# FFN's fourth chunk split ahead of a tile's squares, output projection's first chunk split by halves, last pre-norm's sum inside the first chunk

### What is the reference?

```python
def squared_relu_mlp(h, w1, w2):                      # layers 0 and 1, D_FF = 4096
    return jnp.square(jax.nn.relu(h @ w1)) @ w2
...
y = merged @ w_out                                    # merged: the two gated branches, added
x = x + y
h = rms_norm_2(x, ffn_norm)
x = x + (silu(h @ w_gate) * (h @ w_up)) @ w_down      # D_FF_2 = 2816
```

### What does the change do?

Three places change. In the first block of each squared-ReLU FFN, ScalarE makes the high part of the fourth chunk ahead of the second tile's two squares and no longer behind them. The output projection's first chunk has its high part and its rest made in two halves of 1024 columns, on ScalarE and GpSimd, and TensorE waits for the first half at k = 0 and for the second at k = 4. The ones-matmul of the last pre-norm goes from the middle of the second gated chunk's second token half to k = 6 of the first chunk's second token half, and ScalarE makes the root from it ahead of the third gated chunk's high part, which it made first before.

```diff
--- before.py
+++ after.py
@@ -307,6 +307,7 @@
         root_ready, root_read = sem("root_ready"), sem("root_read")
         split_hi, split_done = sem("split_hi"), sem("split_done")
         first_hi, first_lo, squares_added = sem("first_hi"), sem("first_lo"), sem("squares_added")
+        out_hi, out_lo = sem("out_hi"), sem("out_lo")
         gate_ready, taps_done, conv_ready = sem("gate_ready"), sem("taps_done"), sem("conv_ready")
         diag_ready, pe_taps_done, products_scaled, products_added = map(
             sem, ("diag_ready", "pe_taps_done", "products_scaled", "products_added"))
@@ -524,8 +525,23 @@
                 shift(j)
             rest(DT + 1)
 
-            for c, n in runs(DT + 2, N_CHUNK, [c + i for c in LAST for i in (0, 3)] + [START["uq"] + 1]):
+            def out_rest():
+                c = START["w_out"]
+                p = c % 2
+                pool.wait_ge(out_hi, 1)
+                pool.wait_ge(chunk_done, c - 1)
+                pool.tensor_tensor(wlo[:, p, 0:CW // 2], wraw[:, p, 0:CW // 2], whi[:, p, 0:CW // 2],
+                                   ALU.subtract).then_inc(out_lo, 1)
+                pool.wait_ge(hi_ready, c + 1)
+                pool.tensor_tensor(wlo[:, p, CW // 2:CW], wraw[:, p, CW // 2:CW], whi[:, p, CW // 2:CW],
+                                   ALU.subtract).then_inc(lo_ready, 1)
+
+            for c, n in runs(DT + 2, N_CHUNK, [c + i for c in LAST for i in (0, 3)] +
+                             [START["uq"] + 1, START["w_out"], START["w_out"] + 1]):
                 if c in BY_DVE:
+                    continue
+                if c == START["w_out"]:
+                    out_rest()
                     continue
                 if n > 3:
                     with pool.Fori(0, n // 2) as h:
@@ -776,14 +792,17 @@
                     for j in range(n):
                         c = c0 + j
                         p = c % 2
+                        first = isinstance(b, int) and b == 0
                         if j < 4:
                             emptied(act, c, b * 4)
+                            if first and j == 1:
+                                head(c + 2)
                             if not isinstance(b, int) or 4 * b + j >= 2:
                                 act.wait_ge(hidden_ready, b * 4 + (16 * layer + j - 1))
                             t = Z[:, 2 * p:2 * p + 2, :]
                             act.activation(hh[:, 2 * j:2 * j + 2, :], t, ACT.Square)
                             act.activation(Z[:, 4 + 2 * p:6 + 2 * p, :], t, ACT.Square).then_inc(hidden_sq, 1)
-                        if not (isinstance(b, int) and b == 0 and j == 0):
+                        if not (first and j < 2):
                             head(c + 2, b * 4)
 
                 head(c0 + 2)
@@ -1066,6 +1085,13 @@
                 head(c + 2)
 
 
+            def out_weights():
+                c = START["w_out"]
+                p = c % 2
+                act.wait_ge(raw_loaded[p], 16 * (c // 2 + 1))
+                act.activation(whi[:, p, 0:CW // 2], wraw[:, p, 0:CW // 2], ACT.Copy).then_inc(out_hi, 1)
+                act.activation(whi[:, p, CW // 2:CW], wraw[:, p, CW // 2:CW], ACT.Copy).then_inc(hi_ready, 1)
+
             merge_gates(0)
             for i in range(DN_H):
                 act.wait_ge(gated_ready, i + 1)
@@ -1076,8 +1102,10 @@
             for m in range(4):
                 c = START["dn"] + m
                 multiplied(act, c)
-                if m < 3:
+                if m < 2:
                     head(c + 2)
+                if m == 2:
+                    out_weights()
                 act.wait_ge(merged_ready, m + 1)
                 act.activation(xh[:, 2 * m:2 * m + 2, :], ps[:, pair(c):pair(c) + 2, :], ACT.Copy).then_inc(merged_hi, 1)
                 if m == 3:
@@ -1122,8 +1150,8 @@
                 pre_square(3, TOK[1])
 
             out_boundary()
+            pre_root_of(OUT)
             head(START["ffn_2"] + 2)
-            pre_root_of(OUT)
             for c0, n, k0 in gated_blocks():
                 for j in range(n):
                     c = c0 + j
@@ -2531,7 +2559,16 @@
             for m in range(4):
                 project(START["dn"] + m, hh, hl, k_tiles=4, k0=4, need=operand("dn") if m == 0 else None)
             c = START["w_out"]
-            project(c, xh, xl, need=lambda k: emptied(pe, START["dn"] + k // 2))
+
+            def out_need(k):
+                emptied(pe, START["dn"] + k // 2)
+                if k == 0:
+                    pe.wait_ge(out_lo, 1)
+                if k == DT // 2:
+                    pe.wait_ge(lo_ready, c + 1)
+
+            pe.wait_ge(pair_free[c % 2], c // 2)
+            project(c, xh, xl, need=out_need, start=False)
             project(c + 1, xh, xl)
             project_half(c + 2, 0, xh, xl)
             project_half(c + 3, 0, xh, xl)
@@ -2544,8 +2581,9 @@
 
             _, _, lo_sem, base = pre_norms(OUT)[0]
             for half in range(2):
-                project_half(c + 4, half, xh, xl, need=lambda k: pe.wait_ge(lo_sem, base + DT * half + k + 1))
-                project_half(c + 5, half, xh, xl, midway=((1, 0), pre_sums) if half else None)
+                project_half(c + 4, half, xh, xl, need=lambda k: pe.wait_ge(lo_sem, base + DT * half + k + 1),
+                             midway=((0, 6), pre_sums) if half else None)
+                project_half(c + 5, half, xh, xl)
             for c0, n, k0 in gated_blocks():
                 for j in range(0 if k0 else 2, n):
                     project(c0 + j, xh, xl)
```

### Where does the old version spend its time?

How to read it: one execution, slowest core, us unless ns; L and a number is a source line. 1 busy time by engine, 2 the same in 40 slices (tenths; PEclk the granted TensorE clock), 3 DMA queues, 4 the chain that set the end, 5 groups by cost and what they waited for, 6 DMA issues and landing times.

```text
span 2003.7 us, 25096 instructions
## 1 busy us (share of the span) xinstructions
PE 1938.9 (97%) x9954; PEld 1607.0 (80%) x9954; DVE 829.8 (41%) x1371; ACT 765.0 (38%) x1127; POOL 669.5 (33%) x203
## 2 busy tenths in 40 slices
PE   5998999999999999999999999999999999999999
PEld 4764978888897768888888887778888797888887
DVE  5897721111266364512111386755552342212122
ACT  5565432222345452523232356753434333212221
POOL 2783043444401400243444213221112304444442
PEclk9999999999999999999999999999999999999999
DMA  4211342222221301322222221111112322222222
GB/s 165 85 43 54 87 124 84 105 84 105 86 89 48 121 1 43 107 104 87 102 105 84 106 75 64 64 49 57 43 63 96 114 86 84 105 89 101 105 79 90
DMA packets 30247, 169.41 MB, mean 85 GB/s; under 512 B 3619, under 2 KB 5956, under 8 KB 13252
## 3 DMA queue, kind: packets, MB, share of 16 engines
q1 hardware_dynamic: 30148, 168.00, 23.8%
HBM read 162.22 MB, written 5.77 MB: 84 GB/s over the span
## 4 chain that ended last, share of the span: by engine, by line
PE 87%; DVE 6%; ACT 3%; POOL 2%; DMA 1%; issue 1%; SPq 0%; POOLq 0%; DVEq 0%; ACTq 0%
PE ps L1979 58%; PE ps L2000 8%; PE ps L2335 4%; PE ps L2401 3%; POOL wlo L492 2%; PE ps L2091 1%; ACT whi L560 1%; PE ps L2492 1%; PE ps L2504 1%; DMA wraw<-stream 1%; PE ps L2062 1%; PE ps L2502 1%; PE ps L2242 1%; PE ps L2241 1%; DVE ps L1342 1%
## 5 line engine op out<-in xcount | busy, mean ns | idle before, releaser
L492 POOL TENSOR_TENSOR wlo<-wraw,whi 128x2048 fp32r<-128x2048 f32 (+5 forms) x144 | 598.2, 4154 | 1275.4 <-ACT whi L560 1275.4
L1979 PE MATMUL ps<-xh,whi 128*128 128x512 f32 x1044 | 415.1, 398 | 15.1 <-POOL wlo L492 7.3
L560 ACT ACTIVATE whi<-wraw 128x2048 fp32r<-128x2048 f32 (+4 forms) x161 | 281.4, 1748 | 387.4 <-PE ps L1979 354.5
L1979 PE MATMUL ps<-xh,wlo 128*128 128x512 f32 x1044 | 408.2, 391 | 0.0
L1979 PE MATMUL ps<-xl,whi 128*128 128x512 f32 x1044 | 408.2, 391 | 0.0
L1979 PE MATMUL ps<-hh,whi 128*128 128x512 f32 x752 | 296.1, 394 | 7.1 <-DVE hl L1428 6.6
L1979 PE MATMUL ps<-hl,whi 128*128 128x512 f32 x752 | 293.9, 391 | 0.0
L1979 PE MATMUL ps<-hh,wlo 128*128 128x512 f32 x752 | 293.8, 391 | 0.0
L1979 PEld LDWEIGHTS ps<-xh,whi 128*128 128x128 f32 x1044 | 196.8, 189 | 63.5 <-issue 13.8
L1979 PEld LDWEIGHTS ps<-xl,whi 128*128 128x128 f32 x1044 | 196.8, 188 | 43.1 <-issue 3.1
L1979 PEld LDWEIGHTS ps<-xh,wlo 128*128 128x128 f32 x1044 | 196.7, 188 | 41.3
(11 more groups left out here) (324 smaller groups left out, 2856.7 us busy)
## 6 DMA issues: line engine op xcount, KB each, us to landing
wraw<-stream SPq DMA_DIRECT2D x132, 1024.0 KB, 4.8
wraw<-stream SPq DMA_DIRECT2D x12, 768.0 KB, 4.1
wraw<-stream SPq DMA_DIRECT2D x6, 384.0 KB, 3.1
resid<-x SPq DMA_DIRECT2D x4, 512.0 KB, 6.5
wraw<-stream SPq DMA_DIRECT2D x8, 256.0 KB, 2.9
branch_scratch<-RS SPq DMA_DIRECT2D x8, 256.0 KB, 2.1
wraw<-stream SPq DMA_DIRECT2D x4, 512.0 KB, 3.6
out<-resid SPq DMA_DIRECT2D x4, 512.0 KB, 2.6
```

The lines of the kernel that those rows point to most:

```text
L492: pool.tensor_tensor(wlo[:, p, 0:w], wraw[:, p, 0:w], whi[:, p, 0:w], ALU.subtract).then_inc(lo_ready, 1)
L560: act.activation(whi[:, p, 0:w], wraw[:, p, 0:w], ACT.Copy).then_inc(hi_ready, 1)
L1979: ins = pe.matmul(ps[:, bank + n, :], wt[:, p, w], xt[:, k0 + k, :], start=k == 0 and q == 0, stop=k == k_tiles - 1 and q == 2)
```

### What were the times without the change?

| what | before |
|---|---|
| time, median of 3 (lowest to highest) | 2016.41 us (2012.34 to 2017.96) |
| the profiled execution: its own time, its span | 2005.47 us, 2003.7 us |
| PE busy | 1938.9 us, 97% of the span |
| VectorE, ScalarE, GpSimd busy | 829.8, 765.0, 669.5 us (41%, 38%, 33%) |
| share of the chain that ended last: PE, VectorE, ScalarE, GpSimd, DMA | 87%, 6%, 3%, 2%, 1% |
| mean DMA rate | 85 GB/s |
| mean granted TensorE clock | 0.997 of full speed |

### What happened to the run time?

The changed kernel takes 2003.76 us, the median of 20 executions (2002.35 to 2014.74). The kernel before, timed beside it, takes 2011.52 us (2005.09 to 2018.53, 20 executions).

A forecast was written before the change was run, and what follows sets the result against it. TensorE, busy for 97% of the span, was taken to bound the kernel. Closed waits of 1.5 + 1.3 + 1.6 = 4.4 us (0.22%) gave 2012.0 us, between 2007.5 and 2016.5 us.

The forecast's parts named there:

- The base and the range: Whole kernel: 4.4 us subtracted from 2016.41 us, the median of three executions, giving 2012.0 us, between 2007.5 and 2016.5.
- The sum: Whole kernel: closed waits of TensorE add up as 1.5 + 1.3 + 1.6 = 4.4 us, or 0.22%.
- Layer 0: Squared-ReLU FFN, fourth chunk: its 1.52 us gap closes but nothing is gained, as the next chunk's weight load holds TensorE.
- Layer 1: Squared-ReLU FFN, fourth chunk: its rest comes 1.9 us earlier, the gap closes and no wait follows: 1.5 us.
- The output projection's first chunk: Its 1.32 us wait closes, as the rest by halves has the second half there before k = 4: 1.3 us.
- The last pre-norm: Sum moved 4.3 us ahead; TensorE then waits for the third gated chunk's rest, saving 1.6 us of 2.63.
- The way to a slower kernel: Last pre-norm: late squares' additions stall TensorE at the moved sum, and the third chunk's late rest holds it longer: 2018 us.
- a gain of over 0.3%: Whole kernel: faster by over 0.3% given a chance of 0.17, against 0.79 for within 0.3%.
- That time is lost only where TensorE waits: Whole kernel: the change can only close gaps in which TensorE waits for weights or for a freed bank.

### Why was the prediction wrong?

**The base and the range.** The prediction subtracted 4.4 us from 2016.41 us, the median of three executions, and put 2007.5 to 2016.5 us round the rest. That is the step that failed. Of the three, two (2016.41 and 2017.96 us) were as long as the executions of this kernel at a mean granted clock of 0.993 or less, here called long (2013.8 to 2021.3 us), and the profiled one, 2005.47 us at a mean clock of 0.997, stood on the page as the length without the loss. Over 20 executions the kernel before took 2011.52 us, and the changed kernel's 2003.76 us lies under the range. Of the 8.2 us between forecast and time, 4.9 us are this base; the other 3.4 us are a difference between the medians of 7.8 us where 4.4 us were forecast.

**The sum at an equal clock held.** The main cause of the gain is the waits that were closed: in a fit of the time on the mean granted clock over 179 executions, the change is 4.1 us faster at the same clock (two standard errors: 0.35), where 4.4 us were forecast. In the traces the matched stretches give 1.8 + 1.6 + 1.6 = 5.0 us; the 0.9 us between the two were not traced. So it is in part luck that the sum came so near: two of its terms were 0.3 us too small, and something that was not found takes as much back.

- Layer 0 was to gain nothing, and no gain is shown. The next chunk's weight load starts when it did and takes 17.1 us (17.3 us before), so TensorE waits at the fifth chunk for what it won at the fourth: 1.92 to 3.01 us in the four traces with layer 0's high part moved ahead, 0.27 to 3.71 us in the seven without. How long this wait is differs from execution to execution in either kernel.
- Layer 1, where no such wait follows, was to gain 1.5 us and gains 1.8 us (306.6 to 304.8 us in every trace).
- The output projection's first chunk was to gain 1.3 us and gains 1.6 us (68.95 to 67.33 us). Both terms were read from the idle time before the first matmul, which is less than the wait costs. The timeline of the kernel before, at that chunk:

```profile
1588.47 0.39 PE L1979 MATMUL ps<-hh,wlo 128*128 128x512 f32 x1
1590.18 0.50 PE L1979 MATMUL ps<-xh,whi 128*128 128x512 f32 x1 [1.32 <-POOL wlo L492]
1590.52 0.40 PE L1979 MATMUL ps<-xl,whi 128*128 128x512 f32 x1
1590.76 0.39 PE L1979 MATMUL ps<-xh,wlo 128*128 128x512 f32 x1
```

  Matmuls start every 0.23 us but last 0.39 us, so the idle time counts from an end that overlaps the next start: 1.71 us lie between the starts, 1.48 us over the pitch, and the next start comes 0.11 us late too.
- The last pre-norm was to gain 1.6 us of a wait of 2.63 us, the third gated chunk's rest taking over as what TensorE waits for. It gains 1.58 us, and the wait left is 1.06 us, for that rest. The way to a slower kernel, a stall at the moved sum, did not come: no trace with the sum moved shows TensorE idle ahead of it.

**The term that was missing: the clock.** The means of all executions with a known clock, 2012.98 us before and 2006.61 us after, differ by 6.4 us, 2.3 us more than at the same clock: the changed kernel's mean clock is 0.9947 and the other's 0.9936, and 0.001 is worth 2.03 us. The medians of the first 20 of each differ by 7.8 us because the times form two groups: the median of the kernel before falls between them (8 of 20 at most 2008.2 us, 9 at 2015.7 us or more), that of the changed kernel in the shorter one (16 of 20 at most 2006.2 us). The prediction had no term for this, put the clock at nothing without a reason, and so put a gain of over 0.3% at 0.17; the measured gain is 0.32%, with an interval on both sides of 0.3%. That time is lost only where TensorE waits was wrong as well: in the 24 us of half clock that the first trace of the change shows, TensorE was busy for 10.00 of 10 us, and 11.5 us were lost.

Two things may lie in these 2.3 us. One is half clock behind a closed wait: the wait of 2.6 us at the third gated chunk was followed by half clock in two of the five traces that have it, and the end of the program came 1.5 us later in them (343.3 and 343.5 us behind that matmul, not 341.9 us); with 1.06 us left it was followed by none in six traces. If these shares hold, that is 0.6 us in the mean. With the output projection and the last pre-norm changed alone, the mean clock is 0.9945, nearly that of the whole change, though 12 of 24 executions are long: these lie at 0.9925 in the mean, the long ones of the kernel before at 0.9914.

The other is only counted. Kernels with the FFN part (the fourth chunk's high part ahead of the squares, in one layer or both) had a long execution in 20 of 68 cases, kernels without it in 59 of 111. With long put at 0.993 or less, chance alone gives such a difference about once in 500; put at 0.992 (19 and 49) about once in 25, and at 0.994 (28 and 61) once in 11. The traces point the other way: the 24 us of half clock stand in four of the five with the FFN part and in none of the six without it, two of which have 3.4 and 6.8 us there. So it isn't shown that the change makes long executions rarer. The stretch lies 360 us behind layer 1's fourth chunk, the schedule between is the same to 0.02 us (64.19 and 64.20 us from layer 1's end to 1200 us), and no trace shows a long execution of the kernel before. What moved the clock stays open.

### What carries over to other kernels?

Take the base of a prediction from an execution whose clock is known, and compare executions at the same mean granted clock: here 24 us at half clock cost 11.5 us, over twice the gain. Ahead of closing a wait, ask what the next wait hangs on: in layer 0 the weight load was late anyhow, and the gain of the fourth chunk was given back at the fifth. A wait on TensorE can cost more than the idle time shown, by the overlap of its matmuls (1.6 us for 1.32 us here), and at times some us of half clock follow it.

### What did the runs show of the hardware?

TensorE's clock fell to half behind two waits of 0.6 and 0.2 us, with the engine otherwise busy, and stayed there for 24 us, though TensorE was busy for 10.00 of 10 us in the middle of them; in another execution of the same program it fell there for about 6.8 us (clock 0.66 over 10 us). Of the kernel with only the output projection and the last pre-norm changed, one trace has it there for 6.8 us and another not at all. Section "Part 1: The HAM clock gate" of the Trainium skill's page "TensorE: Matmul & The Clock Gate" says that the unit which watches TensorE runs freely and does not start anew with a kernel, so that the place of a change of clock differs from run to run. The traces agree on the place: in two of the changed kernel's three the matmul right behind the second wait is the first slow one (1204.22 and 1201.98 us), in the third the clock falls 0.6 us behind that matmul's start (1201.5 us, the start at 1200.89). Whether it falls at all differs too: one program, the kernel before, shows half clock behind layer 0's wait (0.66 over 10 us), at 1206 and 1664 us (0.83 over 10 us each), or in none of these places.

One weight load, of layer 0's fifth chunk, took 17.31 us before and 17.12 us after, where the median load of its size lands in 4.8 us; the wait behind it ranged from 0.27 to 3.71 us in the kernel before. What makes this load slow was not measured.
